# Input projection of an encoder layer: half-size products with sums of weights and tokens

**Profile.** How to read it: one execution, slowest core, us unless ns; L and a number is a source line. 1 busy time by engine, 2 the same in 40 slices (tenths; PEclk the granted TensorE clock), 3 DMA queues, 4 the chain that set the end, 5 groups by cost and what they waited for, 6 DMA issues and landing times. The chain is left out here.

```text
span 858.3 us, 13161 instructions
## 1 busy us (share of the span) xinstructions
PE 797.0 (93%) x5207; PEld 712.8 (83%) x5207; DVE 417.5 (49%) x987; ACT 333.5 (39%) x695; POOL 191.3 (22%) x165
## 2 busy tenths in 40 slices
PE   5999999999987989788779999998999998899998
PEld 5999999999974657655569989997999984598997
DVE  6743231011038889589872223224523248966553
ACT  7421011100006868689774433445322114462111
POOL 0121121221211000044443322223022103812220
PEclk9999999999998999979999999998999998999999
DMA  8143333203002000094027677741630100103201
GB/s 330 50 156 125 119 132 134 77 27 106 0 12 64 2 1 1 7 356 146 1 101 252 234 267 260 260 175 50 241 133 25 50 1 24 50 26 104 105 39 73
DMA packets 35993, 92.58 MB, mean 108 GB/s; under 512 B 4696, under 2 KB 13912, under 8 KB 33752
## 3 DMA queue, kind: packets, MB, share of 16 engines
q1 hardware_dynamic: 33488, 82.23, 27.3%
q10 hardware_dynamic: 2448, 9.57, 3.0%
HBM read 76.13 MB, written 16.58 MB: 108 GB/s over the span
## 5 line engine op out<-in xcount | busy, mean ns | idle before, releaser
L233 PE MATMUL in_acc<-in_x_hi,w_hi 128*128 128x384 f32 x216 | 74.4, 345 | 10.5 <-DVE in_x_lo L427 9.7
L233 PE MATMUL mrg_acc<-mrg_a_hi,w_hi 128*128 128x384 f32 x192 | 66.7, 348 | 8.1 <-DVE mrg_a_lo L1829 3.6
L234 PE MATMUL in_acc<-in_x_lo,w_hi 128*128 128x384 f32 x216 | 73.8, 342 | 0.0
L235 PE MATMUL in_acc<-in_x_hi,w_lo 128*128 128x384 f32 x216 | 73.7, 341 | 0.0
L233 PE MATMUL in_acc<-in_x_hi,in_w_hi 128*128 128x384 f32 x216 | 72.6, 336 | 0.0
L235 PE MATMUL in_acc<-in_x_hi,in_w_lo 128*128 128x384 f32 x216 | 72.2, 334 | 0.0
L234 PE MATMUL in_acc<-in_x_lo,in_w_hi 128*128 128x384 f32 x216 | 72.2, 334 | 0.0
L234 PE MATMUL mrg_acc<-mrg_a_lo,w_hi 128*128 128x384 f32 x192 | 65.9, 343 | 0.0
L235 PE MATMUL mrg_acc<-mrg_a_hi,w_lo 128*128 128x384 f32 x192 | 65.8, 343 | 0.0
L233 PE MATMUL mrg_acc<-mrg_a_hi,mrg_w_hi 128*128 128x384 f32 x192 | 64.6, 337 | 0.0
L842 ACT ACTIVATE ahead_ring<-ahead_ring,diff_nmax 128x1024 f32<-128x1024 f32 (+7 forms) x64 | 49.0, 770 | 40.1 <-DVE diff_nmax L799 39.7
(11 more groups left out here) (251 smaller groups left out, 1958.9 us busy)
## 6 DMA issues: line engine op xcount, KB each, us to landing
ahead_ring<-kb_cache SPq DMA_DIRECT2D x16, 1024.0 KB, 7.2
ahead_ring<-vb_cache SPq DMA_DIRECT2D x16, 1024.0 KB, 8.4
qo<-xT SPq DMA_DIRECT2D x16, 576.0 KB, 6.8
w_raw<-w_in SPq DMA_DIRECT2D x11, 512.0 KB, 3.6
plane<-w_in SPq DMA_DIRECT2D x9, 512.0 KB, 3.6
h_scratch<-qo SPq DMA_DIRECT2D x8, 576.0 KB, 5.3
plane<-h_scratch SPq DMA_DIRECT2D x8, 576.0 KB, 15.3
yT<-mrg_mix SPq DMA_DIRECT2D x7, 576.0 KB, 2.8
```

The lines of the kernel that those rows point to most:

```text
L233: pe.matmul(out, w_hi, x_hi, start=start, stop=False)
L234: pe.matmul(out, w_hi, x_lo, start=False, stop=False)
L235: return pe.matmul(out, w_lo, x_hi, start=False, stop=stop)
```

**Old kernel.**

| what | value |
|---|---|
| median of three executions | 857.5 us (855.61 to 860.52) |
| span of the profiled execution | 858.3 us |
| mean granted TensorE clock of that execution | 0.971 |
| PE busy | 797.0 us (93%), 5207 matmuls |
| VectorE (DVE) busy | 417.5 us (49%) |
| ScalarE (ACT) busy | 333.5 us (39%) |
| GpSimd (POOL) busy | 191.3 us (22%) |
| last matmul of the projection starts | 250.94 us |

**Computes.**

```python
h = rms_norm(x, pre_norm_g)                      # x: 1152 tokens x 1024
qa, ka, va, za, qb, kb, vb, zb = split(h @ w_in) # 512,128,128,512,512,512,512,512 columns
oa = window_attention(qa, ka, va)                # then differential attention,
ob = diff_attention(qb, kb, vb)                  # gates, output projection, norms
x = x + rms_norm(concat(oa * silu(za), ob * silu(zb)) @ w_out, post_norm_g)
x = x + sigmoid(x @ w_gate) * rms_norm(p @ w_ple, ple_norm_g)
```

**Change tried.** The tokens are worked on in two groups, 640 and then 512, and the 18 column blocks in nine pairs. For a pair, the 2 x 2 arrangement (two column blocks, two halves of the features) times (two halves of the features, two halves of the tokens) is computed by seven products of half size in place of eight, from four sums of weight quarters and four sums of token quarters, with partial products added up in PSUM and the rest by VectorE and ScalarE. Each half-size product is 4 feature tiles x 3 passes = 12 matmuls of 320 columns (first group) or 256 (second). The very first pair is done plainly, by eight half-size products (96 matmuls), while the sums of the tokens are made. The first group's rows are scaled by the reciprocal RMS after they are taken out, the second group's input is normalised before it is split. All weights are loaded twice, once for each group. GpSimd makes the sums of weights and the low parts of two of the seven operands, VectorE the other five; ScalarE makes the high parts and keeps two of the seven results. The strip table is loaded at the end of the stage, and the stage's semaphores are cleared by SyncE at the start of the next one.

The core of the diff, additions of `project` in the main (the lines that they replace stand in the listing above; wait and store details left out):

```diff
@@ -249,230 +252,707 @@
...
+GROUPS = ((0, 320), (5 * P, 256))
+NPAIR = NB_IN // 2
+KQ = KT // 2
+ORDER = (0, 5, 4, 1, 6, 2, 3)
+FIRST = 8
+SLOTS = 5
...
+        def combo(p, i):
+            return i if p == 0 else 4 + 7 * (p - 1) + i
...
+        def place(c):
+            return (0, c) if c < 4 else (1 + (c - 4) // 7, (c - 4) % 7)
+        def by_pool(c):
+            p, i = place(c)
+            return i > 0 if p == 0 else i in (3, 6)
...
+        def hi_of(c):
+            s = c % SLOTS
+            return w_slot[1][:, KQ * s:KQ * (s + 1), :] if s < 2 else w_hi_more[:, KQ * (s - 2):KQ * (s - 1), :]
+        def lo_of(c):
+            s = c % SLOTS
+            if s == SLOTS - 1:
+                return w_lo_last
+            return w_slot[2][:, KQ * s:KQ * (s + 1), :] if s < 2 else w_lo_more[:, KQ * (s - 2):KQ * (s - 1), :]
+        def quadrant(p, block, half):
+            return raw[(2 * p + block) % 3][:, KQ * half:KQ * (half + 1), :]
+        def source(c):
+            p, i = place(c)
+            if p == 0:
+                return quadrant(0, i // 2, i % 2)
+            j = ORDER[i]
+            if j in (0, 1):
+                return quadrant(p, 0, j)
+            return quadrant(p, 1, 1) if j == 3 else s_raw[{4: 0, 5: 1, 6: 2, 2: 3}[j]]
...
+        def x_half(g, feature_half, token_half):
+            first, n = GROUPS[g]
+            return x_raw[:, KQ * feature_half:KQ * (feature_half + 1), first + n * token_half:first + n * (token_half + 1)]
...
+        def split_x(t, g, j):
+            return t[:, j, :, 0:GROUPS[g][1]]
+        PARTS = ((0, 0, 0), (1, 1, 0), (3, 0, 1), (2, 1, 1))
+        T_FIRST = (5, 4, 6, 3)
+        PLAIN = ((0, 0, 0, 1), (0, 1, 1, 1), (2, 2, 0, 1), (2, 3, 1, 1),
+                 (1, 0, 3, 0), (1, 1, 2, 0), (3, 2, 3, 0), (3, 3, 2, 0))
...
         @block.sync
         def _(sp):
...
+            for q, (_, fh, th) in enumerate(PARTS):
+                for kk in range(KQ):
+                    k = KQ * fh + kk
+                    span = slice(320 * th, 320 * (th + 1))
+                    sp.dma_start(x_raw[:, k, span], xT[:, k, span]).then_inc(x_in[KQ * q + kk], 16)
+            sp.dma_start(raw[2], w_in[NZ + 2]).then_inc(w_in_sem[2], 16)
+            sp.dma_start(consts[:], tables["consts"]).then_inc(consts_in, 16)
+            for k in range(KT):
+                sp.dma_start(x_raw[:, k, 640:TOK], xT[:, k, 640:TOK]).then_inc(x2_in, 16)
+                if k == 0:
+                    diff_q.load_lambda(sp)
...
+            for p in range(1, 2 * NPAIR):
+                for m in (2 * p + 2, 2 * p + 3):
+                    if m < 4 * NPAIR:
+                        load(m)
+                if p >= 2:
...
         @block.scalar
         def _(act):
...
+            def high(c):
+                wait_source(act, c)
+                if c >= SLOTS:
+                    act.wait_ge(product, c)
+                act.activation(hi_of(c), source(c), ACT.Copy).then_inc(w_hi_done, 1)
...
+            def t_high(j):
+                if j == 3:
+                    act.wait_ge(product, FIRST - 1)
+                for kk in range(KQ):
+                    act.wait_ge(t_sums_dve, KQ * {4: 0, 5: 1, 6: 2, 3: 3}[j] + kk + 1)
+                    act.activation(t_hi[:, j, kk, :], t_sums_of(0, j)[:, kk, :], ACT.Copy,
+                                   scale=-1.0 if j == 4 else 1.0).then_inc(t_hi_done, 1)
...
+            def keep(p, i):
+                j = ORDER[i]
+                n = GROUPS[group(p)][1]
+                act.wait_ge(product, at(p, i) + 1)
+                if p > 1:
+                    act.wait_ge(taken, taken_before(p - 1) + (3 if j == 0 else 6))
+                to, b = (e1, bank(p, 0)) if j == 0 else (e5, bank(p, 2))
+                act.activation(to[:, 0:n], acc[:, b, 0:n], ACT.Copy,
+                               scale=1.0 if is_kv(p) else -SCALE).then_inc(copied, 1)
...
+            act.dma_start(raw[0][:, 0:KQ, :], w_in[NZ][:, 0:KQ, :]).then_inc(first_in[0], 16)
+            act.dma_start(gain[:], gains).then_inc(gain_in, 16)
+            act.dma_start(raw[0][:, KQ:KT, :], w_in[NZ][:, KQ:KT, :]).then_inc(first_in[1], 16)
+            act.dma_start(raw[1], w_in[NZ + 1]).then_inc(w_in_sem[1], 16)
...
+            part_high(0)
+            high(1)
+            part_high(1)
+            high(2)
+            high(3)
+            part_high(2)
+            part_high(3)
+            high(4)
             for k in range(KT):
+                square(0, k)
+            t_high(5)
+            high(5)
+            t_high(4)
+            high(6)
+            high(7)
+            t_high(6)
+            high(8)
+            t_high(3)
+            for p in range(1, 2 * NPAIR):
+                for i in range(7):
+                    if ORDER[i] in (0, 4):
+                        keep(p, i)
+                    if at(p, i) + 1 <= LAST_COMBO:
+                        high(at(p, i) + 1)
+                    if (p, i) == (1, 0):
+                        norm[0].scalar(act)
+                    if p == 2 and i in SQUARES:
+                        for k in SQUARES[i]:
+                            square(1, k)
+                    if (p, i) == (3, 0):
+                        norm[1].scalar(act)
+                    if (p, i) == (6, 1):
+                        diff_q.lambda_scalar(act)
+                    if p == NPAIR - 1:
+                        j = ORDER[i]
+                        act.wait_ge(product, at(p, i) + 1)
+                        if j >= 3:
+                            act.wait_ge(t_sums_pool, KQ + {4: 1, 5: 2, 6: 3, 3: 4}[j])
+                        else:
+                            act.wait_ge(h_done, 2 * KT)
+                        act.activation(split_x(t_hi, 1, j), t_source(1, j), ACT.Copy).then_inc(t_hi_done, 1)
+                    if (p, i) in TURNS:
+                        copy_v(TURNS[p, i])
...
+            def low(c):
+                pool.wait_ge(w_hi_done, c + 1)
+                pool.tensor_tensor(lo_of(c), source(c), hi_of(c).bitcast(F32), ALU.subtract).then_inc(w_lo_pool, 1)
+            def weight_sums(p, which):
+                for s in which:
+                    a, b, op = ((quadrant(p, 1, 0), quadrant(p, 1, 1), ALU.add),
+                                (s_raw[0], quadrant(p, 0, 0), ALU.subtract),
+                                (quadrant(p, 0, 0), quadrant(p, 1, 0), ALU.subtract),
+                                (quadrant(p, 0, 1), s_raw[1], ALU.subtract))[s]
+                    wait_raw(pool, 2 * p + 1)
+                    wait_raw(pool, 2 * p)
+                    if p > 1:
+                        old = combo(p - 1, (2, 1, 4, 5)[s])
+                        pool.wait_ge(w_hi_done, old + 1)
+                        wait_lo(pool, old)
+                    if s in (1, 3):
+                        pool.wait_ge(s_done, 4 * (p - 1) + (1 if s == 1 else 2))
+                    pool.tensor_tensor(s_raw[s], a, b, op).then_inc(s_done, 1)
...
+            weight_sums(1, (0, 1, 2, 3))
+            low(combo(1, 3))
+            for p in range(2, 2 * NPAIR):
+                low(combo(p - 1, 6))
+                weight_sums(p, (0, 1, 2, 3))
+                low(combo(p, 3))
+                if p == NPAIR - 2:
...
+            def stats(g):
+                pe.wait_ge(added, KT * (g + 1))
+                pe.wait_ge(consts_in, 16)
+                if g == 1:
+                    pe.wait_ge(v_copied, pieces_before[2])
+                for t in range(TILES[g]):
+                    last = pe.matmul(small[:, 0, t:t + 1], total[g][:, t * P:(t + 1) * P], ones[:, 0:1],
+                                     start=True, stop=True)
+                last.then_inc(sums, 1)
...
+            def three(b, n, c, kk, j, start, stop, again=False):
+                hi, lo = hi_of(c)[:, kk, :], lo_of(c)[:, kk, :]
+                out, high, low = acc[:, b, 0:n], t_hi[:, j, kk, 0:n], t_lo[:, j, kk, 0:n]
+                pe.matmul(out, hi, high, start=start, stop=False, skip_group_check=again)
+                pe.matmul(out, hi, low, start=False, stop=False, skip_group_check=again)
+                return pe.matmul(out, lo, high, start=False, stop=stop, skip_group_check=again)
+            for b, c, j, _ in PLAIN:
+                q = [slot for slot, _, _ in PARTS].index(j)
+                wait_lo(pe, c)
+                for kk in range(KQ):
+                    pe.wait_ge(t_lo_done, KQ * q + kk + 1)
+                    last = three(b, 320, c, kk, j, kk == 0 and c % 2 == 0, kk == KQ - 1 and c % 2 == 1)
                 last.then_inc(product, 1)
...
+            for p in range(1, 2 * NPAIR):
+                n = GROUPS[group(p)][1]
+                for i, j in enumerate(ORDER):
+                    if (p, i) in STATS:
+                        stats(STATS[p, i])
+                    if (p, i) in SPREAD:
+                        spread_rms(SPREAD[p, i])
+                    if (p, i) in TURNS:
+                        turn_v(TURNS[p, i])
+                    c = combo(p, i)
```

(190 more changed lines are left out.)

387 lines of the change are left out of this document (234 added, 153 removed).

**Forecast.** TensorE was taken to bound the projection: -22 us of matmuls, -3 for the earlier start, +10 of idling and +4 of waits and turns made -11 us, so 846.5 us, 8 times in 10 between 835 and 857.

**Effect.** Change in run time: +6.2%.

The changed kernel takes 912.99 us (909.08 to 914.08) against 857.95 us (855.61 to 860.52) run beside it: a ratio of 1.062, with an interval of 1.058 to 1.067 (95%). It is 55 us slower, where 11 us less was forecast.

A forecast was written before the change was run, and what follows sets the result against it.

The forecast's parts named there:

- The arithmetic of the matmuls: TensorE in the projection: fewer columns, 439,296 for 497,664, with matmuls of 0.147 and 0.121 us, take 204 us against 227, 22 less.
- The rival: Projection: short matmuls stay at 0.175 us, 1524 take 267 us, kernel about 895 us; slower by over 0.5% got 0.08.
- That the start begins 3 us earlier: Start of the projection: the first matmul can start some 3 us earlier because the pieces are smaller.
- That TensorE would idle there about 10 us: Second pair's fifth product waits for a take-out queued behind VectorE's token sums, splits, squares and root: about 10 us idle.
- GpSimd has 7.2 us a pair and keeps up: GpSimd's work in each projection pair: at 2.4 us for 1024 elements it needs 7.2 us and keeps up.
- VectorE has about 15 us of work against 12.3 in the second and third pair, 2 us of waits: Second and third pair: VectorE's 15 us exceed TensorE's 12.3, adding 2 us of waits, besides 1 to 2 for turns between products.

**Why the prediction was wrong.**

**The main cause: VectorE and GpSimd shut each other out of SBUF, which the forecast did not reckon with.** The changed kernel gives VectorE 321 instructions in the projection in place of 64, most of them with two inputs in SBUF, and GpSimd over 110 that read SBUF. A VectorE operation on 512 elements with both inputs in SBUF lasts 0.67 to 0.69 us with GpSimd idle or only writing; beside a reading GpSimd it lasts 1.53 us on the mean and up to 2.90. With GpSimd's additions and subtractions replaced by fills (their results left out, waits and order kept) the kernel took 853.8 us where the changed kernel took 913.0 and the one before 858: 59 us, all of the loss and more. The fills were also shorter than the real work, though. With longer fills, so that GpSimd was busy about as long as with the real work, the kernel took 880.1 us, and the tenth of eighteen pairs of column blocks still began at 153 us in place of 191. So 38 us of the loss, in the first group of tokens, are shown to be the shutting out and not GpSimd's slowness. What is lost in the second group of tokens goes with GpSimd's duration (below).

**The arithmetic of the matmuls was right.** It was forecast that a matmul of 320 columns takes 0.147 us and one of 256 takes 0.121, so that the fewer columns save 22 us. The trace has 0.147 and 0.120. The rival, that a shorter matmul isn't faster because the instruction or its weight load sets the pace, is refuted. The 22 us are there, as TensorE's own time, and never reach the end.

**That the start begins 3 us earlier was right**, 6.3 us for 9.7. **That TensorE would idle there about 10 us was too little**: the first two pairs take 59.8 us, for 26.4 of matmuls. With GpSimd only filling they take 48.7. The chain of sums and splits of the tokens, squares, additions and root through ScalarE and VectorE is twice as costly as the forecast had it even undisturbed.

**"GpSimd has 7.2 us a pair and keeps up" is the step that failed**, in two ways. The 2.4 us for 1024 elements came from a stretch where VectorE ran next to nothing: halved, that is 1.2 us for 512, and here it was 1.3 undisturbed and 1.5 to 1.6 on the mean, 8.8 us for the six operations of a pair of the second group. And it is no matter of throughput: a load of the next weights waits for the fifth of these six operations, and GpSimd's first sum for the next pair waits for that load. 7.4 us for the five operations and 4.4 for the load are the 11.8 us that a pair of the second group takes, where 10.1 us of matmuls were reckoned. Two fills more a pair, 1.1 us of GpSimd that reads nothing, made the pairs 1.2 us longer; with the sums made by VectorE they fell to 10.0 to 10.5.

**"VectorE has about 15 us of work against 12.3 in the second and third pair, 2 us of waits" failed in the same place.** The durations it took, 0.62 us for 512 elements, are near those of an undisturbed VectorE (0.68); beside the reading GpSimd the same work took over twice that. The pairs three to nine took 125 us for 86 of matmuls. VectorE's load does count, but through the shutting out: with its scaling left out the kernel took 891.5 us, 21 us less; with GpSimd only filling, the same cut gave 4 us.

The half clock that the waits bring with them, 55 us of it, isn't a further cause as far as it was tried: with TensorE kept busy in six of the waits (27 us of half clock left, mean clock of the stage 0.95 for 0.91) the kernel took 910.6 us beside 909.8.

Even with GpSimd only filling, the change would have gained 6 us (853.8 beside 859.9 for the kernel before), not 11: the first two pairs lose 22 us over their own matmuls, where about 10 were forecast. Moving all of the split and sums to VectorE, with a complete result, gave 879.2 us; no version was found that beats the kernel before.

**What to carry to other kernels.**

Before work is shared out between VectorE and GpSimd, count the instructions of VectorE with two inputs in SBUF and those of GpSimd that read SBUF: where they overlap, one mostly waits for the other (512 elements on VectorE: 0.68 us alone, 1.53 on the mean beside a reading GpSimd), and a split between the two can be slower than VectorE alone (244.6 us for 321 instructions with help, 241.1 for 419 without). Then look for a loop through buffers: an operation that gives a buffer free, the load into it, the first operation that reads the load; its length is a pair's length, however much room each engine seems to have. Fewer matmul columns only pay if the engines that prepare the operands had room for the new work in the same stretch; here VectorE went from 72 us of 251 to 245 of 302. And a price read from a quiet stretch of a trace holds only for a quiet stretch.

**What the runs showed that was not expected.**

- A VectorE instruction with one input in PSUM and one in SBUF isn't slowed by GpSimd at all: 0.48 us for 320 columns and 0.41 for 256 whether GpSimd ran or not, while one of 512 elements with both inputs in SBUF went from 0.68 to as much as 2.90 us beside it.
- Two tensor inputs are not the only case: VectorE's `tensor_scalar` of 128 elements, with one tensor and one column of scalars in SBUF, took 0.28 us alone, up to 1.31 beside a reading GpSimd and still up to 0.70 beside fills. Only nine of them lie in the stage.
- GpSimd is slowed as well: 512 elements take 1.28 to 1.30 us alone, 1.5 to 1.6 on the mean, and 2.86 at the longest.
- A float32r matmul costs its columns at 2.4 GHz and 0.013 to 0.014 us more, at 256, 320 and 384 columns alike (0.120, 0.147, 0.174 us).
- Raising the mean clock of a stage from 0.91 to 0.95 with matmuls of no use changed nothing in the time when the waits behind them were for another engine.
